# Remainders of the weight halves written in place in the ring, with eight buffers for the rounded halves

## The diff under test

`split_lo` is gone. Its place goes to four more buffers for rounded halves (`SPLITS = 8`). VectorE writes the remainder over the raw half in the ring, through `ring_lo`, a float32r view of the same memory, and TensorE reads it from there. A ring slot is therefore reloaded only when TensorE has used its last unit: SyncE waits on `used`, `mixer_used` and `mix_done` instead of the three semaphores of the remainders. The order of the splits and the small work on ScalarE and VectorE is the same in the mixer and in the passes (`HELD = 4` keeps the old places at the start). At the head of each expert stage the fourth and last unit ahead of the sort is split with the first three. All eight units of the pool's weights fit at once, so their splits are done around the end of the first expert stage and no longer between the steps of the mixing.

```diff
-SPLITS = 4
+SPLITS = 8
+HELD = 4
...
         split_hi = sb("split_hi", [P, SPLITS, HALF], F32R)
-        split_lo = sb("split_lo", [P, SPLITS, HALF], F32R)
         cat = sb("cat", [P, 4 * D], F32R)
+        ring_at = nc.sbuf_base
         ring = sb("ring", [P, RING, BLK])
+        ring_lo = nc.alloc_sbuf_tensor_at("ring_lo", [P, RING, BLK], F32R, offset=ring_at)
...
-                eng.wait_ge(mixer_lo, 2 * (b + 1 - (len(DIRECT_BLOCKS) if b > DIRECT0 else 0)))
+                eng.wait_ge(mixer_used, 2 * (b + 1 - (len(DIRECT_BLOCKS) if b > DIRECT0 else 0)))
...
+        def lo_half(slot, half, n=HALF):
+            return ring_lo[:, slot, half * HALF:half * HALF + n]
...
         def wait_released(eng, l, p, order, j, first=0):
 
-            u = units_before(order, j + 1)
-            if split_units(order, j) == 1:
-                wait_used(eng, l, p, first * PASS_UNITS + u)
-            else:
-                eng.wait_ge(moe[l]["lo"], unit_at(p, first * PASS_UNITS + u))
+            wait_used(eng, l, p, first * PASS_UNITS + units_before(order, j + 1))
...
                     else:
-                        sp.wait_ge(pool_lo, 2 * (owner - POOL0 + 1))
+                        sp.wait_ge(mix_done, 2 * (owner - POOL0 + 1))
...
                 for j in range(HEAD_BLOCKS, RING):
-                    sp.wait_ge(moe[l]["lo"], 2 * (j - HEAD_BLOCKS + 1))
+                    wait_used(sp, l, 0, 2 * (j - HEAD_BLOCKS + 1) - HEAD_UNITS)
                     load_moe(l, 0, EARLY, j, j)
...
                     if not first_pass:
                         split(p, 0, 4)
+                        wait_used(act, l, p, 0)
                         y_hi()
...
                 if l == 0:
-                    for u in range(SPLITS - 1):
+                    for u in range(SPLITS - 2):
                         pool_split(u, last_pass)
                 wait_used(act, l, last_pass, units_before(LAST, 4 * len(LAST)))
                 copy(y_last, ps[:, BANK_Y + 2:BANK_Y + 4, :].rearrange("p b n -> p (b n)")).then_inc(m["y_hi"], 1)
                 if l == 0:
+                    pool_split(SPLITS - 2, last_pass)
                     pool_split(SPLITS - 1, last_pass)
...
                         dve.wait_ge(m["hi"], unit_at(p, u + 1))
-                        low(split_lo[:, u % SPLITS, :], raw_half(moe_slot(l, j), h), split_hi[:, u % SPLITS, :]) \
+                        low(lo_half(moe_slot(l, j), h), raw_half(moe_slot(l, j), h), split_hi[:, u % SPLITS, :]) \
                             .then_inc(m["lo"], 1)
...
                 one_pass(last_pass, last_pass=True)
                 if l == 0:
-                    pool_split(0)
+                    for u in range(4):
+                        pool_split(u)
                 for i in range(4):
                     add_y(last_pass, i, True)
...
-            pool_split(1)
             sum_squares(2)
+            pool_split(4)
+            pool_split(5)
...
-                if i in (0, 3):
-                    pool_split(2 + i // 3)
+                if i in (3, 5):
+                    pool_split(6 + i // 5)
...
-                if i in (1, 3):
-                    pool_split(SPLITS + i - 1)
-                    pool_split(SPLITS + i)
...
-            def unit(slot, k, n, off=0):
-                return [w[:, slot, off:off + k * n].rearrange("p (k n) -> p k n", k=k) for w in (split_hi, split_lo)]
+            def unit(slot, block, half, k, n):
+                return [w[:, 0:k * n].rearrange("p (k n) -> p k n", k=k)
+                        for w in (split_hi[:, slot, :], lo_half(block, half))]
```

More of the change, by code:

```diff
@@ L799, in _ @@
                 last.then_inc(normed_hi, 1)
-                split_to(min(j + 1, SPLITS))
+                split_to(min(j + 1, HELD))
             for b in range(4):
                 norm(0, [(t, b, x_loaded[b], 32) for t in range(NT)])
-                split_to(SPLITS + b + 1)
+                split_to(HELD + b + 1)
             def gate_tanh(i):
@@ L973, in _, with pool_split @@
             hi_of_x(3)
-            def pool_split(u, last_pass=None):
+            def pool_split(u, last_pass):
                 if u % 2 == 0:
                     act.wait_ge(pool_in[u // 2], 16)
[L978 to L981, removed]
+                wait_used(act, 0, last_pass, units_before(LAST, 4 * len(LAST)) - SPLITS + u + 1)
                 for k in range(2):
@@ L1000, in split @@
                         copy(split_hi[:, u % SPLITS, :], raw_half(moe_slot(l, j), h)).then_inc(m["hi"], 1)
-                split(0, -8, -5)
+                split(0, -8, -4)
                 act.wait_ge(exp_in, 2 * l + 1)
@@ L1025, in moe_act @@
                 for i in range(8):
-                    if i == 7:
-                        act.wait_ge(gathered, 8 * l + 8)
-                        split(0, -5, -4)
                     act.wait_ge(gathered, 8 * l + max(2 if i < 4 else 4, i + 1))
@@ L1195, in _ @@
             for n in range(4):
-                if n < 2:
-                    pool_split(SPLITS + 2 * n)
-                    pool_split(SPLITS + 2 * n + 1)
                 squares(3, n, mix_step, (4 * n + 2, 4 * n + 4))
@@ L1282, in split_to @@
                     dve.wait_ge(mixer_hi, u + 1)
-                    low(split_lo[:, u % SPLITS, 0:n], raw_half(b % RING, u % 2, n), split_hi[:, u % SPLITS, 0:n]) \
+                    low(lo_half(b % RING, u % 2, n), raw_half(b % RING, u % 2, n), split_hi[:, u % SPLITS, 0:n]) \
                         .then_inc(mixer_lo, 1)
@@ L1323, in _ @@
                 turned_lo(j)
-                split_to(min(j + 1, SPLITS))
+                split_to(min(j + 1, HELD))
             nc.vector.memset(uT[:, :, 0:PAD], 0.0)
-            split_to(SPLITS + 3)
+            split_to(HELD + 3)
             sum_squares(0)
@@ L1892, in pool_split @@
                     cols = slice(k * 512, (k + 1) * 512)
-                    last = low_of(split_lo[:, u % SPLITS, cols], raw_half((POOL0 + u // 2) % RING, u % 2)[:, cols],
+                    last = low_of(lo_half((POOL0 + u // 2) % RING, u % 2)[:, cols], raw_half((POOL0 + u // 2) % RING, u % 2)[:, cols],
                                   vec_sb[:, V_PN + 2 * u + k:V_PN + 2 * u + k + 1], split_hi[:, u % SPLITS, cols])
@@ L2003, in next_unit @@
             def next_unit(k, n, off=0):
-                pe.wait_ge(mixer_lo, stream[0] + 1)
-                slot = stream[0] % SPLITS
+                u = stream[0]
+                pe.wait_ge(mixer_lo, u + 1)
                 stream[0] += 1
-                return unit(slot, k, n)
-            def unit(slot, k, n, off=0):
-                return [w[:, slot, off:off + k * n].rearrange("p (k n) -> p k n", k=k) for w in (split_hi, split_lo)]
+                return unit(u % SPLITS, split_block(u) % RING, u % 2, k, n)
+            def unit(slot, block, half, k, n):
+                return [w[:, 0:k * n].rearrange("p (k n) -> p k n", k=k)
+                        for w in (split_hi[:, slot, :], lo_half(block, half))]
             def channels_job(name, between=lambda q: None):
@@ L2351, in weights @@
                         unit_no[0] += 1
+                        j, h = (u // 2, u % 2) if u < 0 else unit_table(LAST if last_pass else MID)[u]
                         pe.wait_ge(m["lo"], unit_at(p, u + 1))
-                        return unit(u % SPLITS, k, n)
+                        return unit(u % SPLITS, moe_slot(l, j), h, k, n)
                     def project(e, kind, between=lambda q: None):
@@ L2516, in _ @@
                     for h in range(2):
-                        w = unit((2 * g + h) % SPLITS, 2, 512)
+                        w = unit(2 * g + h, (POOL0 + g) % RING, h, 2, 512)
                         for k in range(2):
```

## What the kernel has to compute

```python
def hier_moe(x, norm_w, wg, bg, we, be, w_gate, w_up, w_down):
    h = rms_norm(x, norm_w).reshape(-1, D)
    ...
    for e in range(N_EXPERTS):
        a = jax.nn.silu(h @ w_gate[e]) * (h @ w_up[e])
        y = y + combine[:, e:e + 1] * (a @ w_down[e]).astype(jnp.float32)
    return x + y.reshape(B, S, D).astype(x.dtype)
```

## Baseline

| | |
|---|---|
| median of 3 runs | 1606.94 us (1605.27 to 1608.39) |
| the profiled execution | 1608.32 us, span 1606.4 us |
| mean granted TensorE clock | 0.976 |
| TensorE matmul busy | 1512.7 us (94%), 6750 instructions |
| TensorE weight load busy | 1121.3 us (70%) |
| VectorE busy | 1335.7 us (83%) |
| ScalarE busy | 1056.8 us (66%) |
| remainders `split_lo` (VectorE) | 796 of 128 x 1024, 934.4 us, 1215 ns each |
| rounded halves `split_hi` (ScalarE) | 796 of 128 x 1024, 817.0 us, 1054 ns each |
| expert weight blocks, median from issue to landing | 5.6 us (gate), 8.4 us (up), 7.8 us (down) |
| weights read | 468.30 MB, 294 GB/s over the span |

### Its profile

One profiled execution on the slowest core, in us unless ns is written; L12 is line 12 of the kernel. 1 busy time (PEld: TensorE's weight loads), 2 busy tenths in 40 slices (PEclk: granted clock), 3 DMA queues, 4 the chain that ended last, 5 costly groups with the idle time before them and its releaser, 6 DMA issues.

```text
span 1606.4 us, 20929 instructions
## 1 busy us (share of the span) xinstructions
PE 1512.7 (94%) x6750; PEld 1121.3 (70%) x6750; DVE 1335.7 (83%) x1741; ACT 1056.8 (66%) x1358; POOL 13.2 (1%) x23
## 2 busy tenths in 40 slices
PE   8999899998899999999999999899998999999998
PEld 8997794677666666766666667666666676666675
DVE  4898989666899889888889977789989888898996
ACT  5444342254878767767777775577867776787784
POOL 0000100000000000000000000000000000000000
PEclk9999999999899999999999999999999999999999
DMA  8964542443889989988989993289998998998994
GB/s 238 368 225 130 164 140 90 157 157 114 304 338 393 370 318 380 396 316 335 377 314 380 396 370 105 79 304 360 400 345 334 377 352 322 358 400 311 368 394 162
DMA packets 159756, 471.55 MB, mean 294 GB/s; under 512 B 20922, under 2 KB 40844, under 8 KB 159284
## 3 DMA queue, kind: packets, MB, share of 16 engines
q1 hardware_dynamic: 158148, 466.85, 77.6%
q10 hardware_dynamic: 1520, 3.59, 0.6%
HBM read 468.30 MB, written 4.21 MB: 294 GB/s over the span
## 4 chain that ended last, share of the span: by engine, by line
PE 57%; DVE 26%; issue 10%; ACT 5%; DMA 1%; SPq 0%; DVEq 0%; POOL 0%; ACTq 0%
DVE split_lo L1229 19%; PE ps L1993 10%; PE ps L1995 10%; PE ps L1994 10%; PE ps L2404 7%; PE ps L2370 4%; PE ps L2381 4%; ACT split_hi L756 3%; PE ps L2371 3%; PE ps L2074 3%; DVE x_sb L1752 1%; PE ps L2339 1%; PE ps L2300 1%; PE ps L1974 1%; ACT cat L756 1%
## 5 line engine op out<-in xcount | busy, mean ns | idle before, releaser
L1229 DVE TENSOR_TENSOR split_lo<-ring,split_hi 128x1024 fp32r<-128x1024 f32 x796 | 934.4, 1215 | 165.4 <-ACT split_hi L756 162.3
L756 ACT ACTIVATE split_hi<-ring 128x1024 fp32r<-128x1024 f32 x796 | 817.0, 1054 | 280.1 <-PE ps L1995 169.3
L2370 PE MATMUL ps<-split_hi,cat 128*128 128x512 f32 x1024 | 444.9, 434 | 59.2 <-DVE split_lo L1229 58.9
L2371 PE MATMUL ps<-split_lo,cat 128*128 128x512 f32 x1024 | 412.8, 403 | 0.0
L2370 PEld LDWEIGHTS ps<-split_hi,cat 128*128 128x128 f32 x1024 | 198.7, 194 | 203.8 <-DVE split_lo L1229 155.7
L1993 PE MATMUL ps<-split_hi,cat 128*128 128x512 f32 (+1 forms) x592 | 248.0, 419 | 8.2 <-DVE cat L1229 8.1
L1994 PE MATMUL ps<-split_lo,cat 128*128 128x512 f32 (+1 forms) x592 | 230.0, 388 | 0.0
L1995 PE MATMUL ps<-split_hi,cat 128*128 128x512 f32 (+1 forms) x592 | 229.9, 388 | 0.0
L2371 PEld LDWEIGHTS ps<-split_lo,cat 128*128 128x128 f32 x1024 | 199.3, 195 | 30.9
L1993 PEld LDWEIGHTS ps<-split_hi,cat 128*128 128x128 f32 x592 | 111.8, 189 | 53.2 <-issue 24.3
L1994 PEld LDWEIGHTS ps<-split_lo,cat 128*128 128x128 f32 x592 | 111.8, 189 | 27.8 <-issue 8.1
(11 more groups left out here) (237 smaller groups left out, 1153.4 us busy)
## 6 DMA issues: line engine op xcount, KB each, us to landing
ring<-in_w_gate SPq DMA_DIRECT2D x128, 1024.0 KB, 5.6
ring<-in_w_up SPq DMA_DIRECT2D x128, 1024.0 KB, 8.4
ring<-in_w_down SPq DMA_DIRECT2D x128, 1024.0 KB, 7.8
ring<-in_w_in_e SPq DMA_DIRECT2D x16, 1024.0 KB, 6.6
ring<-in_w_out_e SPq DMA_DIRECT2D x16, 1024.0 KB, 5.1
ring<-in_w_in_e SPq DMA_DIRECT2D x30, 512.0 KB, 4.9
ring<-in_pool_w_o SPq DMA_DIRECT2D x4, 1024.0 KB, 8.3
ring<-in_w_in_e SPq DMA_DIRECT2D x12, 256.0 KB, 6.0
```

The costliest lines, as they stand in the source:

```text
L756: return nc.scalar.activation(out, in_, ACT.Copy, scale=scale)
L1229: return tt(dst, full, hi.bitcast(F32), ALU.subtract)
L2370: mm(ps[:, bank, :], tokens, hi[:, k, :], start=q == 0 and k == 0, stop=False)
L2371: last = mm(ps[:, bank, :], tokens, lo[:, k, :], start=False, stop=q == 7 and k == 1)
```

## Measured

Run time went down by 2.5%.

| | before | after |
|---|---|---|
| median | 1606.11 us (4 runs, 1602.58 to 1608.39) | 1565.67 us (4 runs, 1565.25 to 1567.54) |
| ratio | | 0.9752, 95% interval 0.9732 to 0.9773 |
| span of the profiled execution | 1606.4 us | 1564.0 us |

A forecast was written before the change was run, and what follows sets the result against it. The prediction took the expert stages to be held at VectorE's pace, its lead capped by four buffers; 46 us for experts plus 2 us for the pool's splits gave 1607 - 48 = 1559 us, range 1530 to 1594.

The forecast's parts named there:

- the experts: Expert stages: a larger lead of VectorE saves 1.6 us for each of 29 experts, 46 us.
- the pool's splits: Pool weights' splits move under the last down block, worth 2 us.
- the rest of the mixer: Mixer apart from the pool's splits: nearly nothing changes.
- one stretch of 14 gate and up halves: Chain from 623.35 to 638.95 us: 15.6 us at VectorE's pace, 13.1 us at TensorE's own rate.
- VectorE's stop in the next gate projection: After a down block, the fixed order still stops VectorE until a fold, costing about half a microsecond.
- VectorE's small room: Expert stretch: VectorE, busy 88%, has little room, so 1.6 us an expert is taken instead of 2.0.
- eight halves: Expert stages: the change lets VectorE's lead, capped with four buffers, grow to eight halves.
- Loads and late slots: Ring: slots freed up to eight halves later, loads land 5.6 to 8.4 us after issue; no starving expected.
- The way to a slower kernel: Expert streaming: late releases open load gaps; at 350 GB/s it grows 35 us, to 1642 us; chance of slower 0.11.

## Afterwards

### Why the prediction was right, and which terms were off

**The main cause.** The kernel became 40.4 us faster (1606.11 to 1565.67 us, ratio 0.9752) because ScalarE may run further ahead of TensorE than four units, and VectorE with it. With eight buffers kept but ScalarE held to four units the kernel took 1608.09 us, all of the gain gone; held to six it took 1566.05 us, all of it there. The forecast of 1559 us rested on this mechanism, and it holds: a down unit takes TensorE longer than VectorE (six matmuls of 0.23 us, 1.4 us, against 1.21 us), a gate or up unit takes it less (0.92 us), and the lead gained in the one is spent in the other. TensorE's direct waits for remainders fell from 58.9 to 49.3 us and those of its weight loads from 155.7 to 100.4 us.

**The three terms.** The sum was 46 us for the experts, 2 us for the pool's splits, nothing for the rest of the mixer. By the landmarks of the two profiled executions, which differ by 42.4 us, the experts gained 41.9 us, the pool's splits lost about 4 to 5 us where 2 were to be gained, and the part ahead of the first transposed activation gained 5.6 us that were not forecast. The last two misses, some 7 us and 5.6 us in opposite directions, nearly cancel, so it is in part luck that the total came as close as it did.

**The experts: 1.6 us for each of 29 forecast, 1.4 us measured.** Layer 1's experts gained 21.3 us and layer 0's 20.6 us. The prediction reckoned 2.5 us lost to VectorE's pace in one stretch of 14 gate and up halves, took off half a microsecond for VectorE's stop in the next gate projection, and rounded the 2.0 us down for VectorE's small room. The size is nearly right, the reason for what is missing is not. The prediction looked for the price of the fixed order in the next gate projection; the stop that cost lay under the down block, where the lead is meant to grow. ScalarE, with 22 units split, stands at a gate's tanh until a fold that TensorE reaches after 18. That caps the lead at four units at the one place where it is worth most, and leaves VectorE dry for 2.07 us in the stretch shown. With tanh and gate product moved behind that point (behind the copy of the next expert's slots and two more splits) the kernel took 1529.23 us, about 36 us less. That six units do what eight do fits this cap: in the kernel after ScalarE never stood seven finished halves ahead in layer 1's experts. The lead did not grow to eight halves, as the prediction had it.

**The pool's splits: the wrong sign.** The prediction put them under the last down block and counted a gain of 2 us. ScalarE reaches them only when that block is nearly done, so six units of them (7.46 us) stand in front of a copy that TensorE waits for. From the last transposed activation of layer 0 to the pool's first matmul the time grew from 27.1 to 31.3 us, in which TensorE stood 1.67 us for ScalarE and 2.13 us for VectorE. The stretch behind it, pool mixer and routing, became 0.9 us longer instead of shorter.

**Loads and late slots: right.** The prediction expected no starving although slots are freed up to eight halves later. With half the bytes of layer 1 left out the kernel took 1563.95 us, against 1565.67 us. With ScalarE held to four units and slots still freed late it was 0.21% slower than before (0.06 to 0.37%), a bound on what late slots, remainders in place and moved pool splits cost together; the pool's 4.2 us alone would be 0.26%. The way to a slower kernel, gaps in the loads, did not happen: the rate in layer 1's stage rose from 355 to 372 GB/s.

**VectorE has little room: right, and stronger than thought.** With half of layer 1's remainders left out the kernel took 1519.08 us, 46.6 us less. So after the change the expert stages still run at VectorE's pace, and the stop of VectorE under the down block was paid in full: 32.7 us less waiting gave about 36 us.

**Ahead of the experts.** "In the mixer nearly nothing changes" missed 5.6 us before the first transposed activation. Of these, 1.7 us lie before the routing (383.1 against 381.4 us), which says nothing: kernels with the same mixer as the kernel after had 374.6 to 381.4 us there. The other 3.9 us lie in the routing and the first gate and up projections (49.3 against 45.4 us). That the lead acts there too is likely, but was not tried.

### What to carry to other kernels

More buffers help as far as the engines' program order lets the producer use them. Before adding them, list each place where the producer waits for the consumer and the unit at which each of them then stands; the smallest distance caps the lead. Sort waits by who goes hungry behind them, not by size: here two splits moved into a wait of 121 us gained nothing, and taking away most of one of 57 us gained about 36. Work that is moved "under" a stage is hidden only if its engine can reach it before the stage ends: the pool's splits could not. And price a starved TensorE by matmuls or weight-load time per stretch, since its idle time shows only part.

### What the runs showed of the hardware

- The share of time in which the DMA queues were busy did not show how near their limit was. In the same 426 us it was 0.97 at 372 GB/s, 1.00 at 388 and 1.02 at 408, so 10% more was moved at nearly the same share; halving the bytes of the first of these changed the kernel's time by less than 2 us. In this window ScalarE waited for blocks 11.9 us at 388 GB/s and 19.1 us at 408, and not at all at 372.
- VectorE writes a float32r result over its own float32 operand at the same speed as into another buffer, 1211 against 1215 ns for 128 x 1024. The Trainium skill, VectorE: DVE Perf Modes, The TRN2 errata, gives (N+151)/0.96 ns for a float32 tensor_tensor add, an estimate of 1224 ns here; the expert stages' traces have 1206 to 1228 for this subtraction.
- TensorE's mean granted clock in this window lay close to its upper level, 2.4 GHz, in every run (as a share of it): 0.98 before and after, 0.99 with the lead held to four units and with two splits ahead of each transpose, 1.00 with the tanh later and with half the remainders.
